# Row norms spread over partitions, and forget gates turned, by one turn each and a way through device memory, in a hybrid decoder layer

## The chip, the cores and the metric

The kernel runs as one program on all 8 cores of one Trainium2 chip (trn2). The metric is device time in microseconds (us) of the slowest core. Three runs of the kernel before gave 412.64, 413.07 and 410.88 us, a median of 412.64 us.

Names of engines: PE is TensorE (PEld its weight loads), DVE is VectorE, ACT is ScalarE, POOL is GpSimd, SP is SyncE, which here only issues transfers. `pp` is PSUM, eight banks of 512 float32 columns.

## The reference

One inference step of a hybrid causal decoder layer, for a prompt of 1024 rows and 8 samples of 4 rows, in float32. What matters here is the front of the layer:

```
z = einsum('btd,de->bte', rmsnorm(x, g), w_in)     # one combined projection, 1024 -> 2568 columns
aq, ak, av, af, bq, bk, bv = split(z)
logf = log_sigmoid(af + b_f)                       # forget gates, 8 heads
# forgetting attention (8 heads, 4 kv heads):
c = cumsum(logf, axis=1)
s = (q . k) * scale + c_t - c_s, causal, softmax, times v
# dilated window attention (8 heads, three branches merged), then
# output projection, gated ConvFFN, per-layer embedding
```

`rmsnorm` divides each row by its root mean square. The kernel multiplies raw rows by the weights and scales the products afterwards with the reciprocal root, one number for each of the 1024 + 4 tokens (`rstd`). The cumulative sum of the forget gates runs along the tokens, for each head.

## The kernel before

Each core computes the keys and values of the whole prompt and its own 128 queries (with 2 rows of halo), and one sample of 4 rows. The projection is a list of jobs that `jobs_of` writes out and PE works through in order, each into one PSUM bank; a job's bank is free again once its result was read ("evacuated"). Products are made exact by splitting both factors into a high and a low float32r part and adding three products, so a job of keys or values has 24 matmuls. The jobs:

- V: values, tokens on partitions, 3 column groups of 9 token tiles (group 0 also holds the forget gates). Here `rstd` is one number for each partition, a form that ACT and POOL can scale with.
- BC: for keys and queries the tokens lie along columns, so every partition needs the whole row of 1028 reciprocal roots (`rstd_bc`). DVE builds `diag` (nine 128 x 128 diagonals of `rstd`), PE multiplies ones by it in three pieces of 344, 344 and 340 columns, ACT copies the three banks into `rstd_bc`.
- K: keys, 6 blocks in three pieces each, multiplied by `rstd_bc` by DVE on the way out. In the text K0 is the first block, K1 the second.
- LT: the forget gates `logf` (tokens on partitions, 8 heads of each tile) turned to heads on partitions, by 8 transposes of 128 x 8 into two banks.
- Q: queries, 8 jobs of 8 matmuls with weights of `w_q`. Loads of them take turns in two buffers: `w_q`, and the memory of `diag` once BC is done. Q0, Q2, Q4, Q6 use `diag`; Q1, Q3, Q5, Q7 use `w_q`.

The order is V (27 jobs), BC, K0, LT, Q0, Q1, K1, Q2, Q3, K2, Q4, Q5, K3, Q6, Q7, K4, K5. The last two pieces of keys are worked into the attention.

DVE takes the results of K, LT and Q in the order of the jobs. After Q1 it runs `sum_forgets`: a scan along the 1024 tokens, three subtractions that also reorder the columns, and the addition of a table, after which it signals `forgets_ready`.

SP's queue is written by hand and strictly in order. The lines around the change are these: it loads the weights of Q0 and Q1, then four pieces of key weights, and then

```
sp.wait_ge(sem("forgets_ready"), 1)
sp.dma_start(d["forget_rows"], probs[:HEADS, 1, :]).then_inc(sem("forgets_stored"), 16)
load_q(2)
load_q(3)
sp.wait_ge(sem("forgets_stored"), 16)
```

After that come eight small loads of `forget_halo`, the first attention table, and the weights of Q4 to Q7, each behind a wait for the query job two before it.

Of the kernel before, what the change touches and what calls it, by code (L numbers as in the profile page):

```python
# [12 lines left out]
F32 = mybir.dt.float32  # L13
F32R = mybir.dt.float32r
I32 = mybir.dt.int32
ALU = mybir.AluOpType
# [5 lines left out]
SEQ = 1024  # L22
# [3 lines left out]
HEADS = 8  # L26
# [8 lines left out]
P = 128  # L35
BANK = 512
# [43 lines left out]

def jobs_of():

    jobs = [("V", c, t) for c in range(3) for t in range(NT)]
    jobs += [("BC", 0, q) for q in range(3)]
    queries = iter(range(PAIRS))
    for m, n in enumerate((2, 2, 2, 2, 0, 0)):
        jobs += [("K", m, q) for q in range(3)]
        if m == 0:
            jobs += [("LT", 0, h) for h in range(2)]
        jobs += [("Q", next(queries), 0) for _ in range(n)]  # L90
    return jobs

# [7 lines left out]
def build(nc, d):  # L100
# [138 lines left out]
    x2 = sb(left, "x2", [P, KT, T])  # L239
    xg = sb(left, "xg", [P, KT, T])  # L240

    jobs = jobs_of()
    JOBS = len(jobs)
    job_at = {j: n for n, j in enumerate(jobs)}
# [14 lines left out]

    def bank_of(n):  # L260

        return (n + 6) % 8 if n >= job_at[("K", 1, 0)] else n % 8

    def earlier_in_bank(n):

# [66 lines left out]
    with nc.Block() as block:  # L332
        @block.sync
        def _(sp):
# [60 lines left out]
            def load_q(m):  # L395
                if m >= 2:
                    sp.wait_ge(sem("projected"), job_at[("Q", m - 2, 0)] + 1)
                elif m == 0:
                    sp.wait_ge(sem("projected"), job_at[("BC", 0, 2)] + 1)
                sp.dma_start(w_q_of(m), d["w_q"][m]).then_inc(sem(f"wq_loaded{m % 2}"), 16)  # L400

            def load_bias(u):
# [71 lines left out]
        def _(pool):  # L474
# [14 lines left out]
                    .then_inc(sem("values_scaled"), 1)  # L489
            pool.wait_ge(sem("values_scaled"), NT)  # L490

            pool.wait_ge(sem("act_evac"), 2 * (NT - 1))
            pool.wait_ge(sem("sample_added"), 5)
            for t, r0 in ((NT - 2, 0), (NT - 1, OWN)):
                pool.dma_start(d["va_out"][r0:r0 + ROWS[t], :], v_a[:ROWS[t], t, 0:KV_W]).then_inc(sem("rows_stored"), 16)
# [1 line left out]
            pool.wait_ge(sem("logf_ready"), 1)  # L497
            for t, r0 in ((NT - 2, 0), (NT - 1, OWN)):
                pool.dma_start(d["lf_out"][r0:r0 + ROWS[t], :], logf[:ROWS[t], t, :]).then_inc(sem("rows_stored"), 16)

            pool.wait_ge(sem("tables_loaded"), 16 * 9)
            nc.gpsimd.tensor_scalar(row_ids[:, 0:4], ids[:, 0:1].broadcast_to([P, 4]), 16, None, ALU.mult)\
# [108 lines left out]
        def _(pe):  # L611
# [12 lines left out]
            def job(n):  # L624
                kind, m, q = jobs[n]
                bank = bank_of(n)
                if n >= 8:
                    wait_evacuated(pe, earlier_in_bank(n))
                if kind == "V":
                    if q == 0:  # L630
                        pe.wait_ge(sem("w_lo_ready"), 4 * (m + 1))
                    if q < NT - 1:
                        for k in range(KT):
                            last = values(m, q, k, bank)
                    else:

                        pe.wait_ge(sem("sample_packed"), 2)
                        for k in range(KT):
                            for w in (w_hi, w_lo):
                                last = nc.tensor.matmul(pp[:PACK, bank, 0:V_COLS[m]], x_sample[:, k, :],  # L640
                                                        w[m % 2][:, k, 0:V_COLS[m]], start=(k == 0 and w is w_hi),
                                                        stop=(k == KT - 1 and w is w_lo))
                elif kind == "BC":
                    if q == 0:
                        pe.wait_ge(sem("diag_ready"), 1)
                        pe.wait_ge(sem("small_cleared"), 1)
                    c0, c1 = PIECES[q]
                    last = nc.tensor.matmul(pp[:, bank, 0:c1 - c0], ones[:, :],
                                            diag[:, :, :].rearrange("p t m -> p (t m)")[:, c0:c1], start=True, stop=True)
                elif kind == "K":  # L650
                    c, side = 3 + m // 2, m % 2
                    if q == 0 and side == 0:
                        pe.wait_ge(sem("w_lo_ready"), 4 * (c + 1))
                    c0, c1 = PIECES[q]
                    for k in range(KT):
                        last = three(pp[:, bank, 0:c1 - c0],
                                     [a[c % 2][:, k, side * P:(side + 1) * P] for a in (w_hi, w_lo)],
                                     [a[:, k, c0:c1] for a in (x_hi, x_lo)], k == 0, k == KT - 1)
                elif kind == "LT":
                    pe.wait_ge(sem("logf_ready"), 1)  # L660
                    for i in range(4):
                        last = nc.tensor.transpose(pp[:HEADS, bank, i * P:(i + 1) * P], logf[:, 4 * q + i, :], ident[:, :])
                else:
                    pe.wait_ge(sem(f"wq_loaded{m % 2}"), 16 * (m // 2 + 1))
                    for k in range(KT):
                        last = nc.tensor.matmul(pp[:, bank, 0:T], w_q_of(m)[:, k * P:(k + 1) * P], x_own[:, k, :],  # L666
                                                start=(k == 0), stop=(k == KT - 1))
                last.then_inc(sem("projected"), 1)
# [408 lines left out]
        def _(act):  # L1077
# [59 lines left out]
            nc.scalar.activation(lf_tmp[:, :, :], lf_tmp[:, :, :], ACT.Ln, bias=1.0).then_inc(sem("forget_act"), 1)  # L1137
            for n in range(12, 16):
                split_w(n)
            for t in range(NT - 1):  # L1140
                evacuate_values(2, t)
            for n in range(16, 20):
                split_w(n)
            for q, (c0, c1) in enumerate(PIECES):
                n = job_at[("BC", 0, q)]
                act.wait_ge(sem("projected"), n + 1)
                nc.scalar.copy(rstd_bc[:, c0:c1], pp[:, bank_of(n), 0:c1 - c0]).then_inc(sem("act_evac"), 1)
            for n in range(20, 24):
                split_w(n)

# [156 lines left out]
        def _(dve):  # L1307
# [57 lines left out]
            for t in range(NT - 1):  # L1365
# [8 lines left out]
            nc.vector.reciprocal(rstd[:, :], rstd[:, :]).then_inc(sem("rstd_ready"), 1)  # L1374
            dve.wait_ge(sem("rstd_ready"), 1)
            dve.wait_ge(sem("consts_loaded"), 64)
            nc.vector.tensor_tensor(diag[:, :, :], ident[:, None, :].broadcast_to([P, NT, P]),
                                    rstd[:, :, None].broadcast_to([P, NT, P]), ALU.mult).then_inc(sem("diag_ready"), 1)
            for n in range(8, 12):
                split_w(n)  # L1380
            dve.wait_ge(sem("values_scaled"), NT)
# [26 lines left out]

                return row[:, first:first + 4 * count].rearrange("p (r j) -> p r j", r=4)

            def evacuate_forgets(n, h):

                bank = pp[:HEADS, bank_of(n), :]
                if h == 0:
                    nc.vector.tensor_copy(in_order(lf_row, 0, P), by_class(bank, 0, P)).then_inc(sem("dve_evac"), 1)
                else:
                    nc.vector.tensor_copy(lf_row[:, FAR:SEQ], bank[:, FAR - BANK:BANK])
                    nc.vector.tensor_copy(in_order(lf_row, BANK, 64), by_class(bank, 0, 64)).then_inc(sem("dve_evac"), 1)

            def sum_forgets():  # L1420

                wait_evacuated(dve, job_at[("LT", 0, 1)])
                nc.vector.tensor_tensor_scan(sums, ones[:HEADS, 0:1].broadcast_to([HEADS, SEQ]), lf_row, 0.0,
                                             ALU.mult, ALU.add).then_inc(sem("forget_scanned"), 1)
                dve.wait_ge(sem("forget_scanned"), 1)
                nc.vector.tensor_copy(sum_all[:HEADS, :], sums[:, SEQ - 1:SEQ]).then_inc(sem("forget_scanned"), 1)
                dve.wait_ge(sem("forget_scanned"), 2)
                for first, count in ((0, P), (BANK, 64)):
                    nc.vector.tensor_scalar(by_class(forget, first, count), in_order(sums, first, count), -1.0, sum_all[:HEADS, :],
                                            ALU.mult, ALU.add)  # L1430
                nc.vector.tensor_scalar(forget[:, FAR:SEQ], sums[:, FAR:SEQ], -1.0, sum_all[:HEADS, :],
                                        ALU.mult, ALU.add).then_inc(sem("forget_scanned"), 1)
                dve.wait_ge(sem("forget_scanned"), 3)
                dve.wait_ge(sem("tables_loaded"), 16 * 9)
                nc.vector.tensor_tensor(forget, forget, real, ALU.add).then_inc(sem("forgets_ready"), 1)

# [18 lines left out]
            def evacuate(n):  # L1455
# [5 lines left out]
                if kind == "K":  # L1461
                    evacuate_keys(n, m, *PIECES[q])
                elif kind == "LT":
                    evacuate_forgets(n, q)
                else:
                    evacuate_queries(n, m)
                if jobs[n] == ("Q", 1, 0):
                    sum_forgets()

            dve.wait_ge(sem("act_evac"), 2 * (NT - 1) + 3)  # L1470
            dve.wait_ge(sem("x_lo_ready"), KT)
            dve.wait_ge(sem("squared"), NT)
            dve.wait_ge(sem("x_own_ready"), KT)
# [352 lines left out]
def declare(nc, n_pool):  # L1826
# [4 lines left out]
        d[name] = nc.dram_tensor(f"in_{name}", page, F32, kind="ExternalInput").ap().rearrange(quarters, q=16)  # L1831
    d["pool_f"] = nc.dram_tensor("in_pool_f", [n_pool, PAGE, HEADS], F32, kind="ExternalInput").ap().rearrange(quarters, q=4)
    d |= {n: nc.dram_tensor(n, s, F32, kind="ExternalOutput").ap() for n, s in _OUTS.items()}
    d["forget_rows"] = nc.dram_tensor("forget_rows", [HEADS, SEQ], F32, kind="Internal").ap()
    return d

# [120 lines left out]
```

## Time and profile before

| | |
|---|---|
| median of 3 runs (lowest, highest) | 412.64 us (410.88, 413.07) |
| the profiled execution: span of its slowest core, core 1 | 413.5 us |
| spans of all cores in it | 404.3 to 413.5 us |
| PE busy (share of the span) | 396.8 us (96%) |
| DVE, ACT, POOL busy | 179.7, 137.0, 45.8 us |
| moved by DMA | 84.99 MB, mean 206 GB/s |
| chain that ended last | PE 84%, DMA 7%, DVE 6% |

The span goes from the first to the last instruction of the core. Apart from it the page gives no time of its own for the execution, so the span is what stands beside the median. The chain is the work followed back from the last instruction, at each step to what released it; what is not on it can grow or shrink without moving the end, as long as it stays off it.

### The profile page before, as it was taken

How to read it: one execution, taken by the hardware profiler on the slowest of the kernel's cores; microseconds unless marked ns; L12 is line 12 of the kernel's file. 1: busy time of each engine (PE TensorE's matmuls, PEld its weight loads, DVE VectorE, ACT ScalarE, POOL GpSimd, SP SyncE). 2: the span in 40 equal slices, each digit the busy share in tenths (PEclk: the TensorE clock that was granted, in tenths of full speed). 3: DMA queues.
4: the chain of work that ended last, by engine and by line, in shares of the span. 5: the costliest groups of instructions: out<-in, count | busy, mean ns of one | idle time of the engine just before them, and what ended most of it. 6: DMA issues, size and time to landing. Idle time of an engine off the chain costs nothing.

```text
span 413.5 us, 8758 instructions; the slowest of 8 cores (404.3 to 413.5 us)
## 1 busy us (share of the span) xinstructions
PE 396.8 (96%) x3615; PEld 375.9 (91%) x3615; DVE 179.7 (43%) x559; ACT 137.0 (33%) x320; POOL 45.8 (11%) x86
## 2 busy tenths in 40 slices
PE   8796999999999999998999999899999999999986
PEld 8795999999999999876779759899999999999986
DVE  3563042112722111468884551376655656100174
ACT  3541685231030000245754323354333333211161
POOL 2320054003000001116221000000000000000000
PEclk9898999999999999998999999999999999999999
DMA  8955941507042309519999965999878888888401
GB/s 201 290 120 142 299 138 59 138 0 244 0 154 112 103 0 286 174 21 251 295 318 315 336 260 182 312 344 353 284 283 284 287 288 269 268 284 293 181 0 55
DMA packets 29319, 84.99 MB, mean 206 GB/s; under 512 B 4004, under 2 KB 11368, under 8 KB 27872
## 3 DMA queue, kind: packets, MB, share of 16 engines
q1 hardware_dynamic: 27552, 75.08, 57.2%
q0 software_dynamic: 1584, 9.34, 7.4%
q8 instruction: 29, 0.48, 0.5%
q14 instruction: 10, 0.08, 0.1%
q10 hardware_dynamic: 144, 0.02, 0.0%
HBM read 82.93 MB, written 1.49 MB: 204 GB/s over the span
## 4 chain that ended last, share of the span: by engine, by line
PE 84%; DMA 7%; DVE 6%; SPq 1%; issue 1%; ACT 1%; DVEq 0%
PE pp L981 34%; PE pp L615 28%; DMA x_in<-in_x_t 4%; PE pp L666 4%; PE pp L992 2%; PE pp L830 2%; PE pp L640 2%; PE pp L746 2%; PE pp L775 2%; PE pp L801 2%; DMA w_raw<-in_w_kv 1%; PE pp L847 1%; DMA keep<-in_keep 1%; PE pp L1002 1%; PE pp L810 1%
## 5 line engine op out<-in xcount | busy, mean ns | idle before, releaser
L615 PE MATMUL pp<-x_hi,w_hi 128*128 128x344 f32 (+1 forms) x144 | 46.6, 324 | 0.0
L615 PE MATMUL pp<-x_hi,w_lo 128*128 128x344 f32 (+1 forms) x144 | 46.0, 319 | 0.0
L615 PE MATMUL pp<-x_lo,w_hi 128*128 128x344 f32 (+1 forms) x144 | 45.9, 319 | 0.0
L981 PE MATMUL pp<-xg,table 128*128 128x134 f32 x368 | 43.5, 277 | 0.0
L981 PEld LDWEIGHTS pp<-xg,table 128*128 128x128 f32 x368 | 42.8, 189 | 0.0
L615 PE MATMUL pp<-w_hi,x_lo 128*128 128x256 f32 (+1 forms) x136 | 38.5, 283 | 0.0
L615 PE MATMUL pp<-w_hi,x_hi 128*128 128x256 f32 (+1 forms) x136 | 38.5, 283 | 0.0
L615 PE MATMUL pp<-w_lo,x_hi 128*128 128x256 f32 (+1 forms) x136 | 38.4, 283 | 0.0
L1292 ACT ACTIVATE conv<-up,taps 128x134 f32<-128x134 f32 x44 | 21.7, 497 | 49.3 <-DVE up L1749 49.3
L1155 ACT ACTIVATE probs<-probs,neg_max 128x1024 f32<-128x1024 f32 (+1 forms) x16 | 15.0, 936 | 62.5 <-DVE neg_max L1505 62.5
L981 PE MATMUL pp<-xg,tw_l 128*128 128x134 f32 x288 | 34.0, 277 | 0.0
L981 PEld LDWEIGHTS pp<-xg,tw_l 128*128 128x128 f32 x288 | 33.4, 189 | 0.0
L1755 DVE SCALAR_TENSOR_TENSOR conv<-up,taps,conv 128x134 f32<-128x134 f32 x88 | 31.2, 355 | 2.7 <-ACT conv L1292 1.2
L1439 DVE TENSOR_TENSOR kp<-pp,rstd_bc 128x344 f32<-128x344 f32 (+1 forms) x18 | 9.3, 514 | 48.8 <-PE pp L615 48.8
L615 PEld LDWEIGHTS pp<-x_hi,w_hi 128*128 128x128 f32 x144 | 27.1, 188 | 0.8 <-issue 0.7
L615 PEld LDWEIGHTS pp<-x_lo,w_hi 128*128 128x128 f32 x144 | 27.1, 188 | 0.1
L615 PEld LDWEIGHTS pp<-x_hi,w_lo 128*128 128x128 f32 x144 | 27.0, 188 | 0.0
L615 PEld LDWEIGHTS pp<-w_hi,x_hi 128*128 128x128 f32 x136 | 26.0, 191 | 0.0
L615 PEld LDWEIGHTS pp<-w_hi,x_lo 128*128 128x128 f32 x136 | 25.9, 190 | 0.0
L615 PEld LDWEIGHTS pp<-w_lo,x_hi 128*128 128x128 f32 x136 | 25.9, 190 | 0.0
L1748 DVE TENSOR_TENSOR up<-pp,rs 128x130 f32<-128x130 f32 x44 | 12.9, 293 | 26.2 <-PE pp L981 26.1
L1094 ACT ACTIVATE w_hi<-w_raw 128x512 fp32r<-128x512 f32 (+1 forms) x23 | 13.3, 623 | 32.2 <-PE pp L615 25.6
(279 smaller groups left out, 717.7 us busy)
## 6 DMA issues: line engine op xcount, KB each, us to landing
table<-in_w_up SPq DMA_DIRECT2D x22, 512.0 KB, 5.6
tw_l<-in_w_up SPq DMA_DIRECT2D x16, 512.0 KB, 6.3
w_raw<-in_w_kv SPq DMA_DIRECT2D x20, 256.0 KB, 6.6
x_in<-in_x_rows SPq DMA_DIRECT2D x8, 512.0 KB, 9.5
table<-forget_rows SPq DMA_DIRECT2D x8, 512.0 KB, 11.4
table<-in_w_down SPq DMA_DIRECT2D x8, 512.0 KB, 4.9
x_in<-in_x_t SPq DMA_DIRECT2D x6, 514.0 KB, 9.0
table<-in_w_out SPq DMA_DIRECT2D x6, 512.0 KB, 5.8
```

Source lines behind the costliest of these rows:

```text
L615: ins = nc.tensor.matmul(out, a[p], b[q], start=first and part == 0, stop=last and part == 2)
L640: last = nc.tensor.matmul(pp[:PACK, bank, 0:V_COLS[m]], x_sample[:, k, :], w[m % 2][:, k, 0:V_COLS[m]], start=(k == 0 and w is w_hi), stop ...
L666: last = nc.tensor.matmul(pp[:, bank, 0:T], w_q_of(m)[:, k * P:(k + 1) * P], x_own[:, k, :], start=(k == 0), stop=(k == KT - 1))
L746: last = nc.tensor.matmul(pp[:, 2 * s + j // 2, j % 2 * 2 * P:(j % 2 + 1) * 2 * P], qp[half(s), m, HALO:HALO + OWN], kp[half(s), i, j * 2 ...
L775: last = nc.tensor.transpose(pp[:, turn_bank((u, e)), b * P:(b + 1) * P], probs[:, u % 4, b0:b0 + P], ident[:, :])
L981: last = nc.tensor.matmul(out, slot_of(i)[:, k, :], moving[:, k, :], start=(first and k == 0), stop=(last_part and k == kn - 1))
L1094: nc.scalar.activation(w_hi[c % 2][:, 2 * i:2 * i + 2, 0:w], w_raw[:, n % 4, :, 0:w], ACT.Copy)\
L1155: nc.scalar.activation(row, row, ACT.Exp, bias=neg_max[:, u % 4:u % 4 + 1], scale=-1.0, accum_out=denom[:, u % 4:u % 4 + 1]).then_inc(sem( ...
L1292: nc.scalar.activation(conv[:, j % 6, :], up[:, j, 2:UW], ACT.Identity, scale=taps[:, 2, j:j + 1], bias=taps[:, 3, j:j + 1]).then_inc(sem( ...
L1439: nc.vector.tensor_tensor(kp[:, m, c0:c1], pp[:, bank_of(n), 0:c1 - c0], rstd_bc[:, c0:c1], ALU.mult)\
L1748: nc.vector.tensor_tensor(up[:, j, 0:HALO + OWN], bank[:, 0:HALO + OWN], rs[:, 1, 0:HALO + OWN], ALU.mult)
L1755: nc.vector.scalar_tensor_tensor(out=conv[:, j % 6, :], in0=up[:, j, tap:tap + T], scalar=taps[:, tap, j:j + 1], in1=conv[:, j % 6, :], op ...
```

## The change

It spreads `rstd` and turns `logf` differently. For `rstd`: PE turns `rstd` (128 x 9) by one transpose (job RT, placed between the second and third group of V), ACT copies the 9 rows out, POOL stores them in device memory (`rstd_rows`) and loads them back broadcast to all partitions. The BC jobs, their ACT copies and the diagonals are gone, and with them the wait of the load of Q0's weights. For `logf`: one transpose of 128 x 64 takes the eight full tiles together, DVE copies the 64 rows out, POOL stores them (`lf_rows`) and loads them back as 8 rows of 1024. `sum_forgets` now begins with the three reordering copies that used to read PSUM, and stands after the second piece of K1 in place of after Q1. DVE waits for both round trips through the semaphore `rows_routed`.

```diff
 def jobs_of():
-    jobs = [("V", c, t) for c in range(3) for t in range(NT)]
-    jobs += [("BC", 0, q) for q in range(3)]
+    jobs = [("V", c, t) for c in range(2) for t in range(NT)] + [("RT", 0, 0)] + [("V", 2, t) for t in range(NT)]
...
         if m == 0:
-            jobs += [("LT", 0, h) for h in range(2)]
+            jobs += [("LT", 0, 0)]
...
+    rstd_t = probs[:NT, 1, 0:P]
+    lf_by_class = probs[:HEADS, 1, :]
+    lf_t = diag[:HEADS * (NT - 1), NT - 1, :]
...
             def load_q(m):
                 if m >= 2:
                     sp.wait_ge(sem("projected"), job_at[("Q", m - 2, 0)] + 1)
-                elif m == 0:
-                    sp.wait_ge(sem("projected"), job_at[("BC", 0, 2)] + 1)
...
+            wait_evacuated(pool, job_at[("RT", 0, 0)])
+            pool.dma_start(d["rstd_rows"], rstd_t).then_inc(sem("rows_routed"), 16)
+            pool.wait_ge(sem("rows_routed"), 16)
+            pool.dma_start(rstd_bc[:, :], d["rstd_rows"].rearrange("t j -> (t j)")[None, 0:TOK].broadcast_to([P, TOK]))\
+                .then_inc(sem("rows_routed"), 16)
...
+            wait_evacuated(pool, job_at[("LT", 0, 0)])
+            pool.dma_start(d["lf_rows"], lf_t).then_inc(sem("rows_routed"), 16)
+            pool.wait_ge(sem("rows_routed"), 48)
+            pool.dma_start(lf_by_class.rearrange("h (t j) -> h t j", j=P), d["lf_rows"].rearrange("(t h) j -> h t j", h=HEADS))\
+                .then_inc(sem("rows_routed"), 16)
...
+                elif kind == "RT":
+                    pe.wait_ge(sem("rstd_ready"), 1)
+                    last = nc.tensor.transpose(pp[:NT, bank, 0:P], rstd[:, :], ident[:, :])
...
-                    for i in range(4):
-                        last = nc.tensor.transpose(pp[:HEADS, bank, i * P:(i + 1) * P], logf[:, 4 * q + i, :], ident[:, :])
+                    last = nc.tensor.transpose(pp[:HEADS * (NT - 1), bank, 0:P],
+                                               logf[:, 0:NT - 1, :].rearrange("p t h -> p (t h)"), ident[:, :])
...
             for n in range(12, 16):
                 split_w(n)
+            n = job_at[("RT", 0, 0)]
+            act.wait_ge(sem("projected"), n + 1)
+            nc.scalar.copy(rstd_t, pp[:NT, bank_of(n), 0:P]).then_inc(sem("act_evac"), 1)
...
-            for q, (c0, c1) in enumerate(PIECES):
-                n = job_at[("BC", 0, q)]
-                act.wait_ge(sem("projected"), n + 1)
-                nc.scalar.copy(rstd_bc[:, c0:c1], pp[:, bank_of(n), 0:c1 - c0]).then_inc(sem("act_evac"), 1)
...
-            nc.vector.tensor_tensor(diag[:, :, :], ident[:, None, :].broadcast_to([P, NT, P]),
-                                    rstd[:, :, None].broadcast_to([P, NT, P]), ALU.mult).then_inc(sem("diag_ready"), 1)
...
             def sum_forgets():
-                wait_evacuated(dve, job_at[("LT", 0, 1)])
+                dve.wait_ge(sem("rows_routed"), 64)
+                nc.vector.tensor_copy(in_order(lf_row, 0, P), by_class(lf_by_class, 0, P))
+                nc.vector.tensor_copy(in_order(lf_row, BANK, 64), by_class(lf_by_class, BANK, 64))
+                nc.vector.tensor_copy(lf_row[:, FAR:SEQ], lf_by_class[:, FAR:SEQ]).then_inc(sem("forget_scanned"), 1)
+                dve.wait_ge(sem("forget_scanned"), 1)
...
                 elif kind == "LT":
-                    evacuate_forgets(n, q)
+                    nc.vector.tensor_copy(lf_t, pp[:HEADS * (NT - 1), bank_of(n), 0:P]).then_inc(sem("dve_evac"), 1)
...
-                if jobs[n] == ("Q", 1, 0):
+                if jobs[n] == ("K", 1, 1):
                     sum_forgets()
-            dve.wait_ge(sem("act_evac"), 2 * (NT - 1) + 3)
+            dve.wait_ge(sem("rows_routed"), 32)
```

Three places show how instructions stand. In the rows, a name such as `kp<-pp,rstd_bc` is output and inputs, the figures are partitions x elements, and the bracket names the semaphores waited for; line numbers differ between the two kernels.

On PE, between K0 and K1, before:

```order
L615 MATMUL pp<-x_hi,w_lo 128x340
L662 MATMUL pp<-ident,logf 8x128 [waits logf_ready,act_evac]
L662 MATMUL pp<-ident,logf 8x128 x3
L662 MATMUL pp<-ident,logf 8x128 [waits logf_ready,dve_evac]
L662 MATMUL pp<-ident,logf 8x128 x3
L666 MATMUL pp<-x_own,diag 128x134 [waits wq_loaded0,act_evac]
```

and now:

```order
L628 MATMUL pp<-x_hi,w_lo 128x340
L670 MATMUL pp<-ident,logf 64x128 [waits logf_ready,act_evac]
L675 MATMUL pp<-x_own,diag 128x134 [waits wq_loaded0,act_evac]
L675 MATMUL pp<-x_own,diag 128x134 x7
L675 MATMUL pp<-x_own,w_q 128x134 [waits wq_loaded1,act_evac]
```

Eight transposes became one; the two query jobs behind it are unchanged.

On DVE, from the third piece of K0 (128x340) to the end of K1, before:

```order
L1439 TENSOR_TENSOR kp<-pp,rstd_bc 128x340 [waits projected]
L1415 COPY probs<-pp 8x4x128 [waits projected]
L1417 COPY probs<-pp 8x256 [waits projected]
L1418 COPY probs<-pp 8x4x64
L1444 SCALAR_TENSOR_TENSOR qp<-pp,rstd_bc 128x134 [waits projected] x2
L1423 SCALAR_TENSOR_TENSOR probs<-ones,probs 8x1024 [waits dve_evac]
L1426 COPY sum_all<-probs 8x1 [waits forget_scanned]
L1429 TENSOR_SCALAR probs<-probs,sum_all 8x512 [waits forget_scanned]
L1429 TENSOR_SCALAR probs<-probs,sum_all 8x256
L1431 TENSOR_SCALAR probs<-probs,sum_all 8x256
L1435 TENSOR_TENSOR probs<-probs 8x1024 [waits tables_loaded,forget_scanned]
L1439 TENSOR_TENSOR kp<-pp,rstd_bc 128x344 [waits projected] x2
```

and now:

```order
L1465 COPY diag<-pp 64x128 [waits projected]
L1445 SCALAR_TENSOR_TENSOR qp<-pp,rstd_bc 128x134 [waits projected] x2
L1440 TENSOR_TENSOR kp<-pp,rstd_bc 128x344 [waits projected] x2
L1420 COPY probs<-probs 8x4x128 [waits rows_routed]
L1421 COPY probs<-probs 8x4x64
L1422 COPY probs<-probs 8x256
L1424 SCALAR_TENSOR_TENSOR probs<-ones,probs 8x1024 [waits forget_scanned]
L1427 COPY sum_all<-probs 8x1 [waits forget_scanned]
L1430 TENSOR_SCALAR probs<-probs,sum_all 8x512 [waits forget_scanned]
L1430 TENSOR_SCALAR probs<-probs,sum_all 8x256
L1432 TENSOR_SCALAR probs<-probs,sum_all 8x256
L1436 TENSOR_TENSOR probs<-probs 8x1024 [waits tables_loaded,forget_scanned]
```

The three reordering copies, and the scan with all that follows it, moved behind the first two pieces of K1.

On SP's queue, from the weights of Q0 and Q1 on, now:

```order
L401 DMA diag<-in_w_q 128x1024
L401 DMA w_q<-in_w_q 128x1024
L357 DMA w_raw<-in_w_kv 128x2x256 [waits w_lo_ready] x4
L414 DMA forget_rows<-probs 8x1024 [waits forgets_ready]
L401 DMA diag<-in_w_q 128x1024 [waits projected]
L401 DMA w_q<-in_w_q 128x1024 [waits projected]
L421 DMA forget_halo<-forget_rows 8x256 [waits halo_cleared,forgets_stored]
```

The same instructions stand there before, in the same order; only the first of these rows has lost its wait for the BC job. The two query loads behind `forgets_ready` are those of Q2 and Q3.

## Rows read from the trace of the kernel before

**Rows 1.** Chain that ended last, 88 to 124 us: start, duration, what.
```profile
90.83 1.73 PE pp L648 x6
92.56 11.28 PE pp L615 x72
103.84 0.87 PE pp L662 x8
104.72 3.67 PE pp L666 x32
108.39 11.27 PE pp L615 x72
119.66 3.67 PE pp L666 x32
```
**Rows 2.** DVE's timeline: start, duration, engine, line, operation, [idle before <-releaser].
```profile
104.32 1.07 DVE L1415 COPY probs<-pp 8x512 f32<-8x512 f32 x1
...
105.56 0.60 DVE L1418 COPY probs<-pp 8x256 f32<-8x256 f32 x1
...
108.64 2.27 DVE L1423 TENSOR_TENSOR_SCAN probs<-ones,probs 8x1024 f32<-8x1024 f32 x1
...
111.12 1.03 DVE L1429 TENSOR_SCALAR probs<-probs,sum_all 8x512 f32<-8x512 f32 x2
...
112.45 1.22 DVE L1435 TENSOR_TENSOR probs<-probs 8x1024 f32<-8x1024 f32 x1
...
115.97 0.52 DVE L1439 TENSOR_TENSOR kp<-pp,rstd_bc 128x344 f32<-128x344 f32 x1 [1.88 <-PE pp L615]
```
**Rows 3.** SP's queue, timeline: issues of transfers.
```profile
113.69 0.31 SPq L413 DMA_DIRECT2D forget_rows<-probs  x1
114.04 0.39 SPq L400 DMA_DIRECT2D diag<-in_w_q  x1
114.47 0.43 SPq L400 DMA_DIRECT2D w_q<-in_w_q  x1
```
**Rows 4.** Transfers issued at 113 to 116 us: size, us from issue to landing.
```profile
diag<-in_w_q SPq DMA_DIRECT2D x1, 512.0 KB, 3.4
w_q<-in_w_q SPq DMA_DIRECT2D x1, 512.0 KB, 4.3
```
**Rows 5.** Stretches: PE, PEld, DVE, ACT, POOL busy, PE clock, DMA share, GB/s.
```profile
14.00:19.00 5.00, 3.57 (x19) 3.60 (x20) 2.00 (x2) 2.37 (x3) 1.25 (x2) 0.66 0.95 286
38.00:43.00 5.00, 4.97 (x29) 4.53 (x30) 0.84 (x2) 2.30 (x4) 0.00 (x0) 0.66 1.05 292
39.00:42.00 3.00, 3.00 (x15) 2.65 (x14) 0.77 (x2) 1.46 (x3) 0.00 (x0) 0.50 1.01 266
99.00:113.00 14.00, 14.00 (x103) 13.78 (x102) 7.57 (x13) 0.00 (x0) 0.00 (x0) 1.00 0.22 78
```
**Rows 6.** PE's waits: whom for, us in total, times, longest.
```profile
PE pp L640 <- DMA keep<-in_keep: 3.6, 1, 3.6
...
PE pp L677 <- DVE w_lo L1320: 2.5, 1, 2.5
PE pp L746 <- DVE neg_max L1505: 1.4, 1, 1.4
```
**Rows 7.** POOL's and ACT's timelines: what stands ahead of the added store and copy.
```profile
56.48 10.00 POOL L488 TENSOR_SCALAR v_a<-v_a,rstd 128x264 f32<-128x264 f32 x9 [29.88 <-DVE rstd L1374]
...
70.16 2.18 ACT L1094 ACTIVATE w_hi<-w_raw 128x512 fp32r<-128x512 f32 x4
```
**Rows 8.** Transfers issued at 90 to 100 us, columns as in rows 4.
```profile
w_q<-in_w_q SPq DMA_DIRECT2D x1, 512.0 KB, 6.1
...
va_out<-v_a POOLq DMA_DIRECT2D x1, 128.0 KB, 6.6
...
lf_out<-logf POOLq DMA_DIRECT2D x1, 4.0 KB, 5.6
```
**Rows 9.** Tables loaded from `forget_rows` (one row to all partitions): us to landing.
```profile
DMA to landing us min/median/max: 10.9/11.4/12.8
```

More of the change, by code:

```diff
@@ L260, in bank_of @@
     def bank_of(n):
-        return (n + 6) % 8 if n >= job_at[("K", 1, 0)] else n % 8
+        return (n + 1) % 8 if n >= job_at[("K", 1, 0)] else n % 8
     def earlier_in_bank(n):
@@ L490, in _ @@
             pool.wait_ge(sem("values_scaled"), NT)
-            pool.wait_ge(sem("act_evac"), 2 * (NT - 1))
+            wait_evacuated(pool, job_at[("RT", 0, 0)])
[3 more added lines that the diff above has]
+                .then_inc(sem("rows_routed"), 16)
+            wait_evacuated(pool, job_at[("V", 2, NT - 2)])
             pool.wait_ge(sem("sample_added"), 5)
@@ L642, in job @@
                                                         stop=(k == KT - 1 and w is w_lo))
[L643 to L649, printed above, removed]
+                elif kind == "RT":
+                    pe.wait_ge(sem("rstd_ready"), 1)
+                    last = nc.tensor.transpose(pp[:NT, bank, 0:P], rstd[:, :], ident[:, :])
                 elif kind == "K":
@@ L1409, in by_class @@
                 return row[:, first:first + 4 * count].rearrange("p (r j) -> p r j", r=4)
[L1411 to L1418, printed above, removed]
-            def sum_forgets():
-                wait_evacuated(dve, job_at[("LT", 0, 1)])
+            def sum_forgets():
+                dve.wait_ge(sem("rows_routed"), 64)
[3 more added lines that the diff above has]
+                dve.wait_ge(sem("forget_scanned"), 1)
                 nc.vector.tensor_tensor_scan(sums, ones[:HEADS, 0:1].broadcast_to([HEADS, SEQ]), lf_row, 0.0,
                                              ALU.mult, ALU.add).then_inc(sem("forget_scanned"), 1)
-                dve.wait_ge(sem("forget_scanned"), 1)
+                dve.wait_ge(sem("forget_scanned"), 2)
                 nc.vector.tensor_copy(sum_all[:HEADS, :], sums[:, SEQ - 1:SEQ]).then_inc(sem("forget_scanned"), 1)
-                dve.wait_ge(sem("forget_scanned"), 2)
+                dve.wait_ge(sem("forget_scanned"), 3)
                 for first, count in ((0, P), (BANK, 64)):
@@ L1432, in sum_forgets @@
                                         ALU.mult, ALU.add).then_inc(sem("forget_scanned"), 1)
-                dve.wait_ge(sem("forget_scanned"), 3)
+                dve.wait_ge(sem("forget_scanned"), 4)
                 dve.wait_ge(sem("tables_loaded"), 16 * 9)
@@ L1833, in declare @@
     d |= {n: nc.dram_tensor(n, s, F32, kind="ExternalOutput").ap() for n, s in _OUTS.items()}
+    d["rstd_rows"] = nc.dram_tensor("rstd_rows", [NT, P], F32, kind="Internal").ap()
+    d["lf_rows"] = nc.dram_tensor("lf_rows", [HEADS * (NT - 1), P], F32, kind="Internal").ap()
     d["forget_rows"] = nc.dram_tensor("forget_rows", [HEADS, SEQ], F32, kind="Internal").ap()
```

## The prediction

> **What bounds the kernel now.** I read the chain of waits first. From 90.83 to 123.33 us it holds nothing but PE, piece behind piece: the three BC products for 1.73 us, K0 for 11.28, the eight transposes of the forget gates for 0.87, Q0 and Q1 for 3.67, K1 for 11.27, Q2 and Q3 for 3.67 [rows 1]. So in this stage a microsecond taken off PE comes off the end, and one in which PE stands still is added to it. Then I read DVE's timeline and SP's queue beside it. DVE has slack (it idles 1.88 us for PE ahead of the second piece of K1 [rows 2]). SP waits for `forgets_ready`, stores the gates at 113.69, and only behind that issues the weights of Q2 at 114.04 and of Q3 at 114.47 [rows 3]. Those of Q2 land 3.4 us after issue [rows 4], at 117.4; PE comes to them at 119.66 [rows 1]. The cover is 2.2 us, and on this number the case turns. Last I read the granted clock after PE has stood still, since a new stall would be paid twice [rows 5]. All rows are those of the slowest core.
>
> **What goes from PE.** BC: 1.73 us. LT: eight transposes in 0.87 us, 0.109 each [rows 1]; one stays. RT adds one with the same 128 moving columns. Net: 1.73 + 0.87 - 2 x 0.109 = 2.38 us. The one that stays has weights of 64 columns in place of 8; if it costs twice as much for that, 0.1 us is lost, and were it as quick as nothing, 0.1 is won. I take 2.38.
>
> RT waits for `rstd`, which POOL uses from 56.48 us on [rows 7], while PE comes to RT only with the last third of V: nothing. DVE loses the build of the diagonals and ACT three copies; neither engine is on the chain there: nothing.
>
> **The way of rstd.** ACT copies the 9 rows once its four splits have ended, at 70.16 + 2.18 = 72.34; POOL is free from 66.48 on [rows 7]. A store of this form and a broadcast by POOL are not in the trace. From below: both as quick as SP's load in a quiet stretch, 3.4 us each [rows 4], so `rstd_bc` is there at 79. From above: 6.6 for the store, the slowest of POOL's [rows 8], and 12.8 for the broadcast, the slowest of the tables read from one row [rows 9], so 92. I take the upper one for safety: it decides nothing. DVE wants `rstd_bc` when the first third of K0 ends, before at 92.56 + 3.76 = 96.3 [rows 1], now 1.6 us earlier, 94.7. Covered at both ends. Were it later, DVE would catch up at 0.52 us for every 3.76 of PE, and the first bank is wanted again only after K0, Q0 and Q1: 0 up to a delay of some 10 us. The weights of Q0 and Q1 load earlier than before; PE did not wait for them: nothing.
>
> **The way of logf.** K0 ends on PE at 103.84 - 1.6 = 102.2. DVE evacuates its last piece (0.52 us), then copies 64 x 128, so POOL can store at about 103.1. Two transfers in a row: with 3.4 us each the rows are back at 109.9; with 5.6 each, as a 4 KB store of POOL's took beside 2 MB of loads [rows 8], at 114.3; with 6.6 each, at 116.3. DVE comes to `sum_forgets` after the second piece of K1: 115.97 + 0.52 - 2.38 = 114.1 [rows 2]. So the trip is covered but for 0 to 2.2 us. I take 0, since DMA is busy only 0.22 of the time from 99 to 113 us [rows 5].
>
> The Trainium skill, "DMA: Bandwidth & Descriptors", section "Anatomy of one DMA — SWDGE (gpsimd) path", puts a POOL transfer at about 2.0 us fixed plus the bytes at 436 GB/s. By it the 32 KB would be back at about 107 us (an estimate from that page), where the row of 5.6 us says 114.3. By either the sum is the same; the rule only lowers the chance of the rival in which this trip is late.
>
> **What is late next: the weights of Q2.** `sum_forgets` is not only later but longer, since the copies that were LT's evacuation now open it.
> - Start: 114.1.
> - Three copies: from 104.32 to 106.16 they took 1.84 us out of PSUM [rows 2]. From SBUF they may be quicker: two operations on the same strided shapes, SBUF to SBUF, took 1.03 [rows 2], with a plain third about 1.3. I take 1.84, the row of the same copies; bounds 1.3 and 1.84.
> - Scan to last addition: 108.64 to 113.67, 5.03 us [rows 2].
> - `forgets_ready`: 114.1 + 1.84 + 5.03 = 121.0, where it was 113.67.
> - The load of Q2 is issued 114.04 - 113.67 = 0.37 us later [rows 2, 3], at 121.35, and lands 3.4 us after that, as it did with the same neighbours [rows 4]: 124.75. The slowest of the query loads took 6.1 [rows 8].
> - PE comes to it at 119.66 - 2.38 = 117.28.
>
> PE stands still for 124.75 - 117.28 = 7.5 us; bounds 7.0 (quick copies) and 10.2 (slow landing). Behind the waiting matmul is all the rest of PE's work; nothing passes it. The load of Q3 is issued 0.43 us behind and takes 4.3 [rows 3, 4]: 126.1, while Q2 occupies PE until 124.75 + 1.83 = 126.6: no second stall. The halo loads, the first table and Q4's load follow within some 8 us; Q4 is wanted after K2, another 11 us on: nothing. DVE evacuates the third piece of K1 4 us late, but PE has seven other banks to go through first; the split of the last key weights stands after Q3 and is wanted two key blocks later. POOL's masks and the tables start with the last query job and shift with PE.
>
> **The clock.** PE stood still for 3.6 us before 38 us and for 2.5 us before 15.4 [rows 6]. From 38 to 43 the granted clock is 0.66 in the mean, with 0.50, 1.2 of 2.4 GHz, in 39 to 42: 5 x 0.34 = 1.7 us lost. From 14 to 19 it is 0.66 as well [rows 5]. After 1.4 us, at L746 [rows 6], nothing of the kind is on the page's line of clocks. A stall of 7.5 us is longer than all of these, so I add 1.7; bounds 0, if the clock is back when work starts, and 3.4, if it stays low twice as long.
>
> The Trainium skill, "TensorE: Matmul & The Clock Gate", section "Part 1: The HAM clock gate (the "warmup" mystery)", calls the lower level the default and says that activity releases it. By this rule the work behind the stall starts slow, as in the sum; without it the sum would be 1.7 us less. The rows agree with it.
>
> **Sum.** Against the profiled span: 413.5 - 2.4 + 7.5 + 1.7 = 420.3 us. The median of the runs lies 0.9 below that span, so I forecast 419.4 us. Bounds: 413.5 - 2.5 + 7.0 + 0 - 0.9 = 417.1, and 413.5 - 2.3 + 10.2 + 3.4 - 0.9 = 423.9.
>
> **Rivals.**
> - *The round trip of logf ends last.* For it: POOL's stores of 5.6 and 6.6 us [rows 8]. Against: these ran beside weight loads. With 6.6 each, `sum_forgets` starts 2.2 us later and every later step with it: 421.6 us. It decides from 5.5 us a transfer on. 8%.
> - *No stall, only PE's savings count (faster).* Q2's weights would have to land by 117.28, so be issued by 113.9, so `forgets_ready` come by 113.5. Price: none, 412.6 - 2.4 = 410.2 us. Against it: DVE's order puts the sum behind a piece of K1 that is read out at 114.1, and SP's order puts the load behind the sum. 3%.
> - *Most of the stall is swallowed.* PE's later waits could shrink if the other engines and the transfers get ahead in 7.5 us; the largest I see there is 1.4 us [rows 6], and its operands are themselves made behind PE. Were four fifths of the loss to vanish, about 414 us. 4%.
> - *The broadcast of rstd is late.* Nothing until it is 10 us beyond 94.7, then each us is one us: from 420 upwards. 2%.
>
> **How the numbers follow.** The case as worked out has 83%, the late trip of logf 8, the late broadcast 2: these are slower by over 0.5%, above 414.7 (0.5% is about what a measurement of this kernel can tell from no change). Swallowed, 4%, is within it; no stall, 3%, is faster. The range is 416.7 to 423.5: the bounds of the likeliest case but for the last 0.4 us above, which need both slow ends at once, most of the late trip, and 0.4 below for the spread of the runs.
>
> **What would show it.** On PE a wait of 7 to 8 us ahead of the first matmul of Q2, beginning near 117.3 and released by the load into `diag`; clock 0.50 for some 3 us behind it; no BC, and one transposing matmul in each of the two places. On SP the store of the gates about 7 us later than 113.69. On DVE no wait for a transfer ahead of `sum_forgets` or ahead of K0's first piece. If PE does not wait at Q2, the forecast is wrong as a whole; if it waits and the clock stays up, by 1.7 us; if DVE waits for POOL's load, the first rival holds.

## The result, and the profile after

The changed kernel is slower: 1.0196 times the kernel before, with a 95% interval of 1.0159 to 1.0234, which is 8.1 us on 412.36 (the median of the kernel before over the six runs that stand beside this one). Of its six runs three took 420.32, 420.54 and 421.56 us; in the other three (437.23 to 438.79 us) cores of one die ran at a lower clock, and the ratios here leave such runs out. The profiled execution has a span of 418.7 us.

First the lines of the page that answer to the table ahead of the prediction: the span, PE's busy time, and the rows of PE and its clock in 40 slices.

```profile
span 418.7 us, 8736 instructions; the slowest of 8 cores (411.7 to 418.7 us)
PE 394.4 (94%) x3603; PEld 373.6 (89%) x3603; DVE 177.8 (42%) x559; ACT 136.2 (33%) x318; POOL 47.4 (11%) x90
PE   7999999999659999998989999989999999999986
PEclk9999999999959999999989999999999999999999
```

PE does 2.4 us less work than before and the span is longer. There is a hole in the eleventh and twelfth slice, and the clock dips in the twelfth. PE's waits (whom for, us in total, times, longest) name it, in a row that has no counterpart before:

```profile
PE pp L675 <- DMA diag<-in_w_q: 8.3, 1, 8.3
```

The chain that ended last, 88 to 135 us of core 5, the slowest, shows how it comes about; it answers to [rows 1], [rows 2] and [rows 3] at once.

```profile
96.71 0.11 PE pp L670
96.82 3.67 PE pp L675 x32
100.49 7.56 PE pp L628 x48
...
108.07 0.52 DVE kp L1440
108.59 0.53 DVE probs L1420
109.12 0.23 DVE probs L1421
109.35 0.13 DVE probs L1422
...
109.50 2.29 DVE probs L1424
...
113.32 1.23 DVE probs L1436
...
114.56 0.31 SPq L414
114.87 0.04 issue
114.91 4.98 DMA diag<-in_w_q
...
120.03 5.86 PE pp L675 x32
```

Read it downwards: the transpose (0.11 us) has replaced eight, Q0 and Q1 take 3.67 us as before, and in the middle of K1 the chain leaves PE. It goes through the second piece's evacuation, the three copies, the scan and what follows it, SP's store of the gates, and the load of Q2's weights. Q2 and Q3, 3.67 us in [rows 1], now take 5.86. The clock row of three stretches says why (PE, PEld, DVE, ACT, POOL busy, PE clock, DMA share, GB/s):

```profile
112.00:120.00 8.00, 0.00 (x0) 0.00 (x1) 2.92 (x5) 3.33 (x5) 0.00 (x0) 0.61 0.46 120
120.00:124.00 4.00, 3.97 (x18) 4.00 (x19) 0.03 (x1) 0.00 (x0) 0.14 (x1) 0.50 0.16 52
124.00:128.00 4.00, 4.00 (x31) 4.00 (x31) 2.35 (x6) 0.00 (x0) 0.59 (x1) 0.99 0.74 153
```

The clock fell while PE stood still, and stayed at half (0.50, 1.2 GHz) for the first 4 us of work. The two round trips, on POOL's timeline (start, duration of the issue, idle before and its releaser):

```profile
69.02 0.77 POOL L494 DMA_DIRECT2D rstd_rows<-probs  x1 [6.62 <-ACT v_b L1115]
73.88 0.61 POOL L496 DMA_DIRECT2D rstd_bc<-rstd_rows  x1 [4.08 <-DMA rstd_rows<-probs]
...
97.74 0.58 POOL L509 DMA_DIRECT2D lf_rows<-diag  x1 [6.76 <-DVE diag L1465]
99.86 0.66 POOL L511 DMA_DIRECT2D probs<-lf_rows  x1 [1.53 <-DMA lf_rows<-diag]
```

How long they took to land is in the view of `rstd_rows` (store and broadcast),

```profile
DMA to landing us min/median/max: 4.6/6.3/8.0
```

and in the transfers of 95 to 103 us:

```profile
lf_rows<-diag POOLq DMA_DIRECT2D x1, 32.0 KB, 1.8
probs<-lf_rows POOLq DMA_DIRECT2D x1, 32.0 KB, 2.4
```

The broadcast landed 8.0 us after issue, at 81.9, and the gates' rows 2.4 us after theirs, at 102.3. DVE wanted them at 89.6 and 108.5. Neither was waited for.

A span compares only the slowest cores, and before, the slowest core had lost 3.6 us to a late load of its own [rows 6] and 1.7 to the clock behind it. So I compare stretches core by core, between the starts of five matmuls (the last sample product of V, the first matmul of Q0, the last of Q7, the first of the scores, the first of the output projection). The starts are read to 0.1 us, and the table has medians over the 8 cores, in us.

| kernel | V's end to Q0 | Q0 to Q7's end | scores to output projection | ratio to before |
|---|---|---|---|---|
| before | 14.00 | 48.40 | 80.95 | 1 |
| after | 11.50 | 58.75 | 81.35 | 1.0196 |
| e1_order | 11.50 | 51.65 | 82.15 | 1.0025 |
| e2_move | 14.00 | 56.85 | 80.80 | 1.0183 |
| e3_fill | 11.50 | 56.40 | 80.65 | 1.0088 |
| e4_rstd | 12.30 | 48.40 | 82.00 | 0.9972 |
| e5_order4 | 11.50 | 48.40 | 81.85 | 0.9949 |
| e6_after_q1 | 11.50 | 49.65 | 81.50 | 0.9982 |
| e7_after_k10 | 11.50 | 53.65 | 81.40 | 1.0088 |
| e8_before_order4 | 14.00 | 48.40 | 82.55 | 1.0006 |

The other stretches from the first sample products on agree to within 0.3 us in all kernels, except what follows the start of the output projection in e7_after_k10 (0.4 more). One of these differences belongs to the change: the kernels with RT take 0.13 us longer from the first to the last sample product of V, since RT stands there. The start, up to those products at 31 to 38 us, is bound by loads and differs from core to core in every kernel. The change wins 2.50 us in the first column, gives 0.13 of them back in V, and loses 10.35 in the second column. That is 8.0 us, where the runs show 8.1. The third column's 0.4 is within what that column varies by without a change (see e8_before_order4).

### The profile page after: what moved, and what is told of

Its sections match the earlier page's. It is cut to its first block, busy times and chain, and to the rows that moved or that the text cites. A ratio compares the mean times of both kernels' runs of the same rounds, so it can differ in the third digit from the quotient of the medians.

```text
span 418.7 us, 8736 instructions; the slowest of 8 cores (411.7 to 418.7 us)
## 1 busy us (share of the span) xinstructions
PE 394.4 (94%) x3603; PEld 373.6 (89%) x3603; DVE 177.8 (42%) x559; ACT 136.2 (33%) x318; POOL 47.4 (11%) x90
## 4 chain that ended last, share of the span: by engine, by line
PE 82%; DMA 7%; DVE 6%; issue 2%; ACT 1%; SPq 1%; ACTq 0%; DVEq 0%
PE pp L990 33%; PE pp L628 26%; DMA x_in<-in_x_t 4%; PE pp L675 4%; PE pp L1001 2%; PE pp L784 2%; PE pp L839 2%; PE pp L810 2%; PE pp L653 1%; PE pp L819 1%; DMA diag<-in_w_q 1%; PE pp L856 1%; PE pp L1011 1%; PE pp L755 1%; PE pp L971 1%
## 5 line engine op out<-in xcount | busy, mean ns | idle before, releaser
L1103 ACT ACTIVATE w_hi<-w_raw 128x512 fp32r<-128x512 f32 (+1 forms) x23 | 13.3, 622 | 28.4 <-PE pp L628 24.1
```

Source lines behind the costliest of these rows:

```text
L1103: nc.scalar.activation(w_hi[c % 2][:, 2 * i:2 * i + 2, 0:w], w_raw[:, n % 4, :, 0:w], ACT.Copy)\
```

## The experiments

**e1_order**: the changed kernel, with Q2's and Q3's loads ahead of the wait for the gates.

```diff
             for n in range(20, 4 * CHUNKS):
                 load_w(n)
+            load_q(2)
+            load_q(3)
             sp.wait_ge(sem("forgets_ready"), 1)
             sp.dma_start(d["forget_rows"], probs[:HEADS, 1, :]).then_inc(sem("forgets_stored"), 16)
-            load_q(2)
-            load_q(3)
```

> The changed kernel with one edit on SP's queue: the loads of Q2's and Q3's weights stand ahead of the wait for forgets_ready, not behind it. Theory (the loss is PE's stall for these weights and the half clock behind it): no wait of PE at Q2, clock 1.00 in that stretch, and only PE's savings of 2.4 us are left: 410.0 us, ratio to before 0.994. Rival 1 (the stall only moves, to the next job that needs what the sum of the gates sets free, such as the weights of Q4 behind the halo loads): PE waits 3 us or more at Q4, time 413 or above. Rival 2 (the round trips through device memory cost time of their own): time above 412.4 with no wait at Q2.

Measured: 1.0025 (0.9997 to 1.0054). The wait at Q2 is gone and so are 7.1 of the 10.35 us. But the theory said 0.994, and here the first rival holds: the stall moves to Q4, though it is shorter there than the 3 us that the rival named. The chain of the slowest core, 100 to 150 us:

```profile
112.34 3.67 PE pp L675 x32
116.01 7.39 PE pp L628 x47
123.40 5.92 DMA diag<-in_w_q
129.31 0.14 issue
129.45 5.54 PE pp L675 x32
```

Q2 and Q3 start on time and run at full clock. The next load into `diag`, Q4's, is issued at 123.40, and lands 5.92 us later, where PE wanted it at about 127.2. SP's queue says what stood ahead of it:

```profile
115.17 0.30 SPq L416 DMA_DIRECT2D forget_rows<-probs  x1
117.05 5.70 SPq L421 DMA_DIRECT2D forget_halo<-forget_rows  x8
122.79 0.55 SPq L407 DMA_DIRECT2D table<-forget_rows  x1
123.40 0.42 SPq L401 DMA_DIRECT2D diag<-in_w_q  x1
```

Eight small loads take 5.70 us of the queue to issue. PE waits at Q4 for 1.1 to 2.7 us over the cores, and on four of them the clock falls too. In the changed kernel this second wait was hidden behind the first: PE came to Q4 10 us later.

**e2_move**: the kernel before, with nothing changed but the place of the sum.

```diff
-                if jobs[n] == ("Q", 1, 0):
+                if jobs[n] == ("K", 1, 1):
                     sum_forgets()
```

> The kernel before with one edit: DVE runs the sum of the forget gates behind the second piece of K1, as the changed kernel does, but with everything else as before (BC, eight transposes, copies out of PSUM at LT). Theory (the place of the sum on DVE makes the stall): the last addition ends at 116.5 + 5.0 = 121.5 on the time scale of before, Q2's weights are issued at 121.9 and land at 125.3 to 126.9, PE wants them at 119.7: a stall of 5.6 to 7.2 us and 2 us by the clock, time 420 to 421.5, ratio 1.018 to 1.022. Rival (the round trips make it, not the place): no stall over 1 us and a time within 1 us of before.

Measured: 1.0183 (1.0138 to 1.0228), a wait at Q2 of 5.4 to 7.7 us over the cores, 7.7 on the slowest, and 8.45 us more from Q0 to Q7's end. The theory holds: one moved call on DVE, with no round trip in the kernel, makes the stall. In that stretch it loses 1.9 us less than the changed kernel. Of these, 0.9 are the copies with which the sum begins there; the other 1.0 lies in the landings and the low clock, which differ by as much from core to core, and was not separated further.

**e3_fill**: the changed kernel, with 36 more matmuls ahead of PE's wait for Q2's weights.

```diff
                 else:
+                    if m == 2:
+                        for _ in range(36):
+                            nc.tensor.matmul(pp[:, bank, 0:P], ones[:, :], ones[:, :], start=True, stop=True)
                     pe.wait_ge(sem(f"wq_loaded{m % 2}"), 16 * (m // 2 + 1))
```

> The changed kernel with 36 more matmuls of ones by ones (128 columns, about 0.21 us each, 7.7 us in all) on PE ahead of its wait for Q2's weights, so that PE works through the stall. Their result is overwritten. Theory (the half clock behind the stall is a cost of its own, about 2.2 us): the weights land at the same time, the clock stays at 1.00, Q2 and Q3 take 3.7 us and not 5.9, and the time falls by about 2 us to 418.5, ratio to before 1.015. Rival (the clock does not depend on the standing still, or its cost is hidden by something else that is late): 420.5 as the changed kernel, ratio 1.020.

Measured: 1.0088 (1.0053 to 1.0122), and 2.35 us less than the changed kernel from Q0 to Q7's end. The chain and the clock of core 5, the core whose stall is shown above:

```profile
111.50 8.04 PE pp L675 x72
119.54 3.67 PE pp L678 x32
```

```profile
112.00:120.00 8.00, 8.00 (x74) 8.00 (x73) 2.69 (x5) 3.07 (x5) 0.00 (x0) 1.00 0.45 139
120.00:124.00 4.00, 4.00 (x35) 4.00 (x35) 1.05 (x3) 0.00 (x0) 0.00 (x0) 1.00 0.04 9
```

The filler (8.04 us, under the number of its line, L675) covers the stall, the clock stays at 1.00, and Q2 and Q3 (now L678) take 3.67 us. So standing still had cost 2.2 us beyond its own length on this core. About 2.0 of them are the half clock, by 5.86 us against the 3.90 that the two jobs take behind a wait with the clock up; the other 0.23 come with any wait (see the last section). Work without any use made the kernel faster, although the filler is longer than the stall that it covers on six of the eight cores (6.5 to 8.03 us). The forecast of 1.015 lies outside the interval: the gain is larger than was written. Against the changed kernel it is 1.1% or about 4.5 us by the two ratios, more than the 2.35 us of that stretch and the 0.7 of the attention; their intervals together leave it open whether the rest is real.

**e4_rstd**: the rstd half alone. It keeps the jobs, the ACT copy, POOL's store and broadcast load of `rstd`, and has the transposes, copies and the place of the sum as before. The lines are a part of its difference from the kernel before.

```diff
-    jobs = [("V", c, t) for c in range(3) for t in range(NT)]
-    jobs += [("BC", 0, q) for q in range(3)]
+    jobs = [("V", c, t) for c in range(2) for t in range(NT)] + [("RT", 0, 0)] + [("V", 2, t) for t in range(NT)]
...
+            pool.dma_start(d["rstd_rows"], rstd_t).then_inc(sem("rows_routed"), 16)
+            pool.wait_ge(sem("rows_routed"), 16)
+            pool.dma_start(rstd_bc[:, :], d["rstd_rows"].rearrange("t j -> (t j)")[None, 0:TOK].broadcast_to([P, TOK]))\
+                .then_inc(sem("rows_routed"), 16)
```

> The rstd half of the change alone: one transpose, store and broadcast load in place of BC; the forget gates are turned and summed as before. Theory (this half is hidden but for what it takes off PE): 1.73 - 0.11 = 1.6 us faster, 410.8 us, ratio 0.996; DVE doesn't wait for the broadcast at K0, PE nowhere new. Rival (the broadcast or its traffic costs something): a DVE wait for rstd_bc ahead of K0's first piece, and a time of 412.4 or above.

Measured: 0.9972 (0.9950 to 0.9995), with 1.70 us less from V's end to Q0 (1.6 with RT's share in V) and nothing more from there to Q7's end. The theory holds; DVE goes into K0's first piece without a wait. This half is a gain.

**e5_order4**: the changed kernel, with the loads of Q2 to Q5 ahead of the wait for the gates.

```diff
+            load_q(2)
+            load_q(3)
+            load_q(4)
+            load_q(5)
             sp.wait_ge(sem("forgets_ready"), 1)
             sp.dma_start(d["forget_rows"], probs[:HEADS, 1, :]).then_inc(sem("forgets_stored"), 16)
-            load_q(2)
-            load_q(3)
...
-            for m in range(4, PAIRS):
+            for m in range(6, PAIRS):
                 load_q(m)
```

> The changed kernel with the loads of Q2's to Q5's weights ahead of the wait for forgets_ready on SP's queue. Before this, moving only Q2 and Q3 ahead let PE wait 1.1 to 2.7 us at Q4, whose weights stood behind the eight halo loads. Theory (both waits are places in SP's queue, and the round trips through device memory cost nothing): PE waits for no query weights, the clock stays at 1.00, and PE's savings of 2.4 us are left: ratio 0.994 (0.991 to 0.997). Rival (the way of the gates costs time elsewhere, in the attention): no wait at a query job, and a ratio of 0.998 or above.

Measured: 0.9949 (0.9920 to 0.9978). That is 2.1 of 413 us, where PE saves 2.4 (the 2.50 of the first column less RT's 0.13). The chain of the slowest core, 90 to 150 us, is PE throughout:

```profile
96.75 3.67 PE pp L677 x32
100.42 11.27 PE pp L630 x72
111.69 3.67 PE pp L677 x32
115.36 11.29 PE pp L630 x72
126.65 3.67 PE pp L677 x32
130.31 11.29 PE pp L630 x72
```

From Q0 to Q7's end it takes 48.40 us, the time of before. So both waits were places in SP's queue. This is the lowest ratio of all versions, below both kernels; its interval overlaps that of e4_rstd, so these two are not told apart.

**e6_after_q1** and **e7_after_k10**: the changed kernel, with the sum of the gates behind Q1 and behind the first piece of K1, in place of the second.

```diff
-                if jobs[n] == ("K", 1, 1):
+                if jobs[n] == ("Q", 1, 0):
                     sum_forgets()
```

This is the edit of e6_after_q1; in e7_after_k10 the new line has `("K", 1, 0)`.

> The changed kernel with the sum of the forget gates back behind Q1 on DVE, SP's queue as in the changed kernel. Theory (the stall at Q2 follows the place of the sum, and with it right behind Q1 the round trip of the gates is what starts it): DVE waits some 3 us for the load from lf_rows, the last addition ends 4 to 5 us earlier than in the changed kernel, PE waits 2 to 4 us at Q2 in place of 6.5 to 8.3, and the ratio to before is 1.002 to 1.010. Rival (the stall depends on something else than the sum's end): a wait at Q2 of over 6 us as in the changed kernel, ratio 1.02.

> The changed kernel with the sum of the forget gates one piece of K1 earlier, behind the first in place of the second. Theory: everything from the sum to the landing of Q2's weights moves 3.8 us earlier, so PE waits 2.7 to 4.5 us at Q2, the clock still falls, and the ratio is 1.006 to 1.012. Rival (round trip late): DVE waits for the load and the gain in the stall is smaller than 3 us.

Measured: 0.9982 (0.9955 to 1.0008) and 1.0088 (1.0050 to 1.0127). The wait at Q2 over the cores is 0.2 to 2.6 us in e6, 2.8 to 4.4 in e7, and 6.5 to 8.3 in the changed kernel: it follows the place of the sum. e6 was better than I had written (1.002 to 1.010, with 2 to 4 us at Q2), since the round trip is quicker than I took it. DVE waits only 1.5 us for it there, on the slowest core:

```profile
102.57 0.30 DVE L1445 SCALAR_TENSOR_TENSOR qp<-pp,rstd_bc 128x134 f32<-128x134 f32 x1 [1.54 <-PE pp L675]
104.35 0.62 DVE L1420 COPY probs<-probs 8x512 f32<-8x512 f32 x1 [1.48 <-DMA probs<-lf_rows]
```

So the move behind the second piece of K1, which gives the round trip room, gave it far more than it needs: on core 5 of the changed kernel the rows are back at 102.3 us and the sum starts at 108.5, 6.2 us later. Most of PE's wait is these 6 us: its median over the cores is 7.4 us in the changed kernel and 1.0 in e6.

**e8_before_order4**: the kernel before, with the loads in the order of e5_order4.

> The kernel before with the loads of Q2's to Q5's weights ahead of the wait for forgets_ready, as a control. Theory (before, PE waited for no query weights, so the order of SP's queue costs nothing): ratio 1.000, within 0.3%. Rival (the early loads are a gain of their own, by less traffic later): 0.997 or below, and then the gain of the changed kernel with this order is not its own.

Measured: 1.0006 (0.9982 to 1.0031), the second column 48.40. The order of the queue is worth nothing by itself, so the gain of e5_order4 is the change's own. In this control the attention takes 82.55 us where before it took 80.95, with the same code there. In part it is the clock: from 165 to 250 us the mean granted clock is 0.98 on all eight cores of e8, and before it was 0.98 on four and 1.00 on the other four. Why it falls on some cores and not on others was not looked into, and differences of 1.6 us in the third column say nothing of the change.

## Why the prediction was right, and where its sizes were off

The time, the direction and the cause came out as forecast. Point by point:

- **What goes from PE**: 2.38 us forecast, 2.37 measured, 2.50 from V's end to Q0 less the 0.13 of RT in V. The wide transpose takes the 0.11 us of a narrow one.
- **The way of rstd**: forecast back between 79 and 92 us, and covered. The store landed after 4.6 us and the broadcast after 8.0, both between the bounds, and DVE did not wait.
- **The way of logf**: forecast back between 109.9 and 116.3 on the time scale of before. It came back some 4.5 us after POOL's first issue (1.8 for the store, 2.4 for the load, and the handing over), where the lowest bound had 6.8. The step chose its lower bound too high: a small transfer in a quiet stretch was put at the 3.4 us of a 512 KB load [rows 4]. It stayed off the sum, but the same excess of caution made the first rival (8%) too likely. The rule of the Trainium skill in "DMA: Bandwidth & Descriptors", section "Anatomy of one DMA — SWDGE (gpsimd) path", about 2.0 us and the bytes at 436 GB/s, gives an estimate of 2.1 us for 32 KB, and the trace has 1.8 and 2.4 there. For the store of `rstd`, 4.5 KB beside 204 GB/s of other traffic (69 to 74 us), the rule gives an estimate of 2.0 us, and the trace has 4.6.
- **The copies**: 1.84 us taken, about 0.9 on the chain (0.53 + 0.23 + 0.13). From the start of the first to the end of the last they take 0.96 us out of SBUF, where they took 1.84 out of PSUM. The lower bound of 1.3 fits the three durations (0.61, 0.39 and 0.28 us), but the second and the third each start 0.16 us before the one ahead ends, so the stretch is shorter than their sum.
- **The landing of Q2's weights**: 3.4 us taken, 5.0 on the profiled core, 3.2 to 5.0 over the cores. The copies came out 0.9 us too long and the landing up to 1.6 too short, and partly by luck they set each other off: stall forecast 7.5 us, measured 8.3 there, and 6.5 to 8.3 over the cores with a median of 7.4.
- **No second stall**: right for the changed kernel, but only because the first stall was so long. The prediction named the halo loads as "within some 8 us" and let K2 hide them; e1_order showed that once Q2 is on time, K2's 11 us no longer do. There Q4's load is issued 7.4 us after K2 begins and lands after 5.9, 13.3 us against K2's 11.3.
- **The clock**: 1.7 us taken, 2.2 on the profiled core, and 2.2 to 3.3 over the cores (Q2 and Q3 took 5.86 to 6.92 us in place of 3.67). This term was mis-sized: the loss of 1.7 us in [rows 5] was read as that of any such stretch, but behind a longer standstill the low clock lasted some 4 us of work, and 0.23 us come with any wait. The forecast was 6.8 us against 412.64, and 8.1 were measured. As a mean over the cores this term is what the forecast lacks (2.6 us, against a stall of 7.3); on the profiled core the stall (0.8 us more) weighs more than the clock (0.5 more).
- **A row of the clock misread**: the prediction says that after the wait of 1.4 us at L746 nothing of the kind is on the page's line of clocks. That line has an 8 in its nineteenth slice, 186 to 196 us, and the stretch right behind that wait, which ended at 191.5, ran at 0.57 in the mean (columns as in [rows 5]):

```profile
192.00:196.00 4.00, 4.00 (x30) 3.06 (x30) 2.63 (x6) 0.83 (x3) 1.68 (x2) 0.57 1.00 171
```

  So the clock can fall around a much shorter wait than those of 2.5 and 3.6 us. The forecast did not hang on it, as its own stall was longer than all of them.
- **The rivals**: no swallowing, no late round trip of either kind, and no case without a stall.

## What to carry to other kernels

In a queue that is issued strictly in order, a load behind a wait is as late as what it waits for: before an instruction is moved later, list all that stands behind its signal in every queue, not only those who use its result. Look for the second such place too, since a long stall hides a shorter one behind it. Count a long stall of PE at more than its length: the stalls of 2.8 us and more seen here cost another 1.7 to 3.3 us, most of it by the clock. A round trip through device memory that was started early enough was a cheap way here to turn or spread a few rows: PE saved 2.4 us, and nothing waited for it in the changed kernel.

## What the runs showed of the hardware

At the query jobs the clock fell behind long standstills and not behind short ones, with a mixed stretch between. The time that the two query jobs behind a wait took, core by core:

| wait at the query job | the two jobs behind it |
|---|---|
| 0.2 to 1.6 us (e6_after_q1, e1_order: 10 cores) | 3.90 to 3.91 us |
| 1.9 to 2.7 us (same kernels: 6 cores) | 3.90 or 3.91 us on 2, 5.31 to 5.57 on 4 |
| 2.8 to 4.4 us (e7_after_k10: 8 cores) | 5.39 to 6.43 us |
| 5.4 to 7.7 us (e2_move: 8 cores) | 5.40 to 6.61 us |
| 6.5 to 8.3 us (the changed kernel: 8 cores) | 5.86 to 6.92 us |

Without a wait the two take 3.67 us, counted from the end of the matmul ahead. So any wait, even one of 0.2 us, costs another 0.23. Of these 0.16 are an overlap that is lost: without a wait the first matmul starts 0.16 us before the one ahead of it ends. With waits of 2.8 us and more the clock fell on every core. Length alone does not decide it: waits of 2.5 and 2.6 us left the clock up (core 2 of e1_order, core 3 of e6_after_q1), and one of 1.9 did not (core 3 of e1_order). In the attention before, the clock fell around a wait of 1.4 us, where PE had been busy for only 9.97 of the 12 us from 180 to 192.

The same load of 512 KB, with Q3's issued 0.43 us behind it, took 3.2 to 5.0 us to land over the eight cores of one execution, which is a spread that one row of a trace does not show.
